# Two phase-table buffers, an earlier copy of the lag matrices, other banks for a gated unit, and one set of matrices moved to GpSimd

### What is the reference?

```python
z = rmsnorm(hs, mix_norm) @ w_in                     # u_s5, x_lru, g_lru, gates
# S5: ab = exp((lr + i*li) * dt), bb = zero-order hold of b
s[t] = ab * s[t-1] + bb @ u[t]                       # per group, 64 complex states
y    = Re(c @ s) + d_skip * u
y    = gelu(y);  y_a = (y * sigmoid(y @ w_glu + b_glu)) @ w_proj
y_b  = rglru_branch(x_lru, g_lru) @ lru_w_proj
hs   = hs + (gate0 * y_a + gate1 * y_b) @ w_out
hs   = hs + ffn(rmsnorm(hs, ffn_norm))               # dense, then top-2 of 8 experts
```

### What does the change do?

The phase table gets two buffers, alternated by block, so that the wait before it goes from the scan of the block before to that of two blocks before; the decay row, still single, is written after the table. In the first block the table's steps wait for one square each instead of for all six. The output matrices `m2` move from VectorE to GpSimd, behind the table. ScalarE copies `tapsT` before it empties the unit's bank, not after. The gated unit's second half sums in the `side` banks instead of `acc`. In the last block a warm-up of the Gelu table goes, the `zt` copy comes ahead of a Gelu, and the two TensorE pieces inside the last unit come one job earlier.

```diff
...
@@ -158,13 +159,13 @@
         m3 = place("m3", [P, GB, P], at=f)
         m1t = place("m1t", [P, GB, P], at=f)
         tapsT = place("tapsT", [GS, PADW], at=f)
-        phase = place("phase", [P, 2, GB, NC], at=f)
+        phases = place("phases", [P, 2, 2, GB, NC], at=f)
         decay = place("decay", [P, GB, NC], at=f)
         rot = place("rot", [P, GB, NC], at=f)
         rot2 = place("rot2", [P, GB, NC], at=f)
         turned = place("turned", [P, GB, NC], at=f)
         state = place("state", [P, GB, NC], at=f)
-        swapped = place("swapped", [P, GB, NC], at=f)
+        swapped = rot2
         pbuf = place("pbuf", [P, 2, 6, GB * GC], at=f)
         bx = place("bx", [P, GB, GC], at=f)
         by = place("by", [P, GB, GC], at=f)
...
@@ -301,6 +301,10 @@
         acc = ctx.enter_context(nc.psum_tensor("acc", [P, 2, 2, 512], F32))
         side = ctx.enter_context(nc.psum_tensor("side", [P, 4, 512], F32))
 
+        def glu_sums(g, i):
+
+            return side[:, 2 * i:2 * i + 2, :] if g else acc[:, i, :, :]
+
         def merge_sums(m):
 
             return (side[:, 0:2, :], side[:, 2:4, :]) if m % 2 else (acc[:, 0, :, :], acc[:, 1, :, :])
@@ -592,8 +596,8 @@
                         pool.dma_start(gw[:, r, :, :], wg[l, :, r, :, :]).then_inc(wg_landed, 16)
                     for b in range(2):
                         pool.dma_start(pbuf[:, b, :, :], s5m[l, b, :, :, :]).then_inc(pb_landed[b], 16)
-                link(g.memset(phase[:, 0, :, 0:1], 1.0))
-                link(g.memset(phase[:, 1, :, 0:1], 0.0))
+                link(g.memset(phases[:, :, 0, :, 0:1], 1.0))
+                link(g.memset(phases[:, :, 1, :, 0:1], 0.0))
                 link(g.memset(tapsT[:, 0:PADW - P], 0.0))
                 link(g.memset(decay[:, :, 0:1], 0.0))
                 for b in range(NB):
@@ -625,18 +629,19 @@
                     g.tensor_tensor(m1t[:, :, :].rearrange("p g (j h) -> p g j h", h=GC), by_group(pt1), by_group(pt2),
                                     ALU.add).then_inc(m1t_ready, 1)
 
-                    if done:
-                        pool.wait_ge(rot_ready, done)
-                    else:
+                    phase = phases[:, b % 2]
+                    if done > 1:
+                        pool.wait_ge(rot_ready, done - 1)
+                    if not done:
                         pool.wait_ge(turn_ready, 1)
                     pool.wait_ge(m1t_ready, done + 1)
-                    col1 = lambda x: x[:, gs].unsqueeze(2).to_broadcast([P, GB, NC - 1])
-                    link(g.tensor_copy(decay[:, :, 1:NC], col1(mag8)))
                     link(g.tensor_copy(phase[:, :, :, 1], turn[:, :, 0, gs]))
                     k = 1
                     for i in range(1, 7):
                         k *= 2
                         n = min(k, NC - k)
+                        if not done:
+                            pool.wait_ge(turn_ready, i + 1)
                         pair = [P, 2, GB, n]
                         br, bi = (turn[:, x, i, gs].unsqueeze(1).unsqueeze(3).to_broadcast(pair) for x in range(2))
                         z1, z2 = (x[:, 0:2 * GB * n].rearrange("p (t g c) -> p t g c", t=2, g=GB) for x in (pt1, pt2))
@@ -644,10 +649,22 @@
                         tt(z2, phase[:, :, :, 0:n], bi, ALU.mult)
                         g.tensor_tensor(phase[:, 0, :, k:k + n], z1[:, 0, :, :], z2[:, 1, :, :], ALU.subtract)
                         last = g.tensor_tensor(phase[:, 1, :, k:k + n], z1[:, 1, :, :], z2[:, 0, :, :], ALU.add)
-                        if i < 6:
-                            link(last)
-                    last.then_inc(tab_ready, 1)
+                        link(last)
+                    if done:
+                        pool.wait_ge(rot_ready, done)
+                    col1 = lambda x: x[:, gs].unsqueeze(2).to_broadcast([P, GB, NC - 1])
+                    g.tensor_copy(decay[:, :, 1:NC], col1(mag8)).then_inc(tab_ready, 1)
                     pool.wait_ge(tab_ready, done + 1)
+                    if done:
+                        pool.wait_ge(p3_done, done)
+                    w4 = [P, GB, L, GC]
+                    ab = lambda x: x[:, 1:L + 1, gs].rearrange("p j g -> p g j").unsqueeze(3).to_broadcast(w4)
+                    cb = lambda i: pbuf[:, b % 2, i, :].rearrange("p (g h) -> p g h", g=GB).unsqueeze(2).to_broadcast(w4)
+                    q4 = lambda x: x[:, :, :].rearrange("p g (j h) -> p g j h", h=GC)
+                    d4 = pt1[:, :].rearrange("p (g j h) -> p g j h", g=GB, h=GC)
+                    g.tensor_tensor(d4, ab(apr), cb(2), ALU.mult)
+                    tt(q4(m2), ab(api), cb(3), ALU.mult)
+                    g.tensor_tensor(q4(m2), q4(m2), d4, ALU.add).then_inc(m2_ready, 1)
 
             pool.wait_ge(xl_ready, 5 * DK)
             pool.wait_ge(prep_pool, 16 * 2)
@@ -837,15 +854,14 @@
 
             def s5_last(l, n):
 
-                a.activation(warm[:, :], ones[:, 0:1], ACT.Gelu_apprx_tanh)
                 act.wait_ge(p3_done, n + 1)
                 a.activation(ys[:, 1, :, :], side[:, 0, 0:GB * NC].rearrange("p (g c) -> p g c", g=GB), ACT.Copy)\
                     .then_inc(ys_ready, 1)
-                act.wait_ge(y_in, 16 * (l + 1) * MT)
-                a.activation(yt3[0:GS, :, :], yt3[0:GS, :, :], ACT.Gelu_apprx_tanh).then_inc(y1_ready, 1)
                 act.wait_ge(zt_done, l + 1)
                 a.activation(zt[0:NC, :].rearrange("c (j g h) -> c g j h", g=GB, j=L),
                              side[0:NC, 1, :].rearrange("c (g j h) -> c g j h", g=GB, j=L), ACT.Copy).then_inc(zt_ready, 1)
+                act.wait_ge(y_in, 16 * (l + 1) * MT)
+                a.activation(yt3[0:GS, :, :], yt3[0:GS, :, :], ACT.Gelu_apprx_tanh).then_inc(y1_ready, 1)
                 act.wait_ge(yz_done, l + 1)
                 a.activation(yt3[GS:P, :, :].rearrange("p (b j) c -> p b (j c)", b=2), side[GS:P, 2:4, 0:L // 2 * NC],
                              ACT.Gelu_apprx_tanh).then_inc(y1_ready, 1)
@@ -861,6 +877,12 @@
                     kind, m = KIND[k]
                     if k >= 10 and k % 6 == 4:
                         s5_back(l, (k - 10) // 6)
+                    b, part = slot_of(k)
+                    if part == 0:
+                        n = l * NB + b
+                        act.wait_ge(taps_done, n + 1)
+                        a.activation(tapsT[:, PADW - P:PADW], side[0:GS, 2, TAPS:TAPS + P], ACT.Copy)\
+                            .then_inc(taps_ready, 1)
                     if l or k > 2:
                         arrived(u0 + k)
                     src = acc[:, k % 2, :, 0:TH]
@@ -895,9 +917,6 @@
                         continue
                     n = l * NB + b
                     if part == 0:
-                        act.wait_ge(taps_done, n + 1)
-                        a.activation(tapsT[:, PADW - P:PADW], side[0:GS, 2, TAPS:TAPS + P], ACT.Copy)\
-                            .then_inc(taps_ready, 1)
                         act.wait_ge(p1_done, n + 1)
                         a.activation(m1[:, :, :], side[:, 0, :].rearrange("p (g s) -> p g s", g=GB), ACT.Copy)\
                             .then_inc(m_act, 1)
@@ -932,8 +951,8 @@
                             act.wait_ge(y2_ready, n - 1)
                         if v == 0 and i == 0:
                             act.wait_ge(ybl_ready, (l + 1) * MT)
-                        a.activation(live(l, gt[:, i, :]), summed(l, acc[:, i, :, :]), ACT.Sigmoid,
-                                     bias=col("b_glu", l, 2 * v + i)).then_inc(acc_free[i], 1)
+                        a.activation(live(l, gt[:, i, :]), summed(l, glu_sums(v, i)), ACT.Sigmoid,
+                                     bias=col("b_glu", l, 2 * v + i)).then_inc((side_free if v else acc_free)[i], 1)
                     for i in range(2):
                         act.wait_ge(y2_ready, l * MT + 2 * v + i + 1)
                         a.activation(y2h[:, 2 * v + i, AT0[l]:T], ft[:, i, AT0[l]:T], ACT.Copy).then_inc(y2h_ready, 1)
@@ -1277,22 +1296,12 @@
                                                           in1=side[:, 1, i * P:(i + 1) * P], op0=ALU.mult, op1=ALU.add)
                         last.then_inc(m_dve, 1)
 
-                        if n:
-                            dve.wait_ge(p3_done, n)
-                        gs = slice(l * GROUPS + b * GB, l * GROUPS + (b + 1) * GB)
-                        w4 = [P, GB, L, GC]
-                        ab = lambda x: x[:, 1:L + 1, gs].rearrange("p j g -> p g j").unsqueeze(3).to_broadcast(w4)
-                        cb = lambda i: pbuf[:, b % 2, i, :].rearrange("p (g h) -> p g h", g=GB).unsqueeze(2).to_broadcast(w4)
-                        q4 = lambda x: x[:, :, :].rearrange("p g (j h) -> p g j h", h=GC)
-                        d4 = dt1[:, :].rearrange("p (g j h) -> p g j h", g=GB, h=GC)
-                        tt(d4, ab(apr), cb(2), ALU.mult)
-                        link(tt(q4(m2), ab(api), cb(3), ALU.mult))
```

(31 more changed lines are left out.)

### What does the profiler show before the change?

The page is one execution under the profiler, slowest core; times in us unless marked ns, Lnnn a source line. Parts: engine busy times, 40 slices in busy tenths (PEclk is TensorE's granted clock), DMA queues, the critical chain, the costliest instruction groups (busy, mean ns, idle before and its releaser), DMA issues. The chain is left out here.

```text
span 1781.3 us, 26935 instructions
## 1 busy us (share of the span) xinstructions
PE 1656.2 (93%) x10652; PEld 1474.0 (83%) x10652; DVE 1017.9 (57%) x1286; ACT 778.5 (44%) x949; POOL 361.5 (20%) x662
## 2 busy tenths in 40 slices
PE   5799989989999999998999989979999999999992
PEld 5798989989999999998887768757888777777872
DVE  7767375543332333324657656358656866965985
ACT  4254363233221222223353452237545755755772
POOL 7667550020000000004577620020000000000001
PEclk9899999999999999998999999989999999999996
DMA  4522222455223222224532222339856966976994
GB/s 158 115 80 79 77 66 84 144 183 207 83 95 95 84 88 89 95 84 138 123 92 77 76 74 83 108 119 414 306 195 237 376 225 233 384 260 221 366 368 159
DMA packets 99444, 291.24 MB, mean 163 GB/s; under 512 B 27376, under 2 KB 27504, under 8 KB 99200
## 3 DMA queue, kind: packets, MB, share of 16 engines
q1 hardware_dynamic: 84624, 245.43, 40.5%
q0 software_dynamic: 9504, 33.60, 5.3%
q10 hardware_dynamic: 5200, 10.64, 1.8%
HBM read 261.39 MB, written 28.24 MB: 163 GB/s over the span
## 5 line engine op out<-in xcount | busy, mean ns | idle before, releaser
L1728 PE MATMUL acc<-xh,wh 128*128 128x264 f32 (+1 forms) x1584 | 377.6, 308 | 6.1 <-DVEq L1364 2.2
L1144 DVE TENSOR_TENSOR mwl<-mraw,mwh 128x1024 fp32r<-128x1024 f32 x288 | 337.7, 1220 | 73.1 <-ACT mwh L1039 72.3
L1728 PE MATMUL acc<-xl,wh 128*128 128x264 f32 (+1 forms) x1584 | 369.7, 303 | 0.0
L1728 PE MATMUL acc<-xh,wl 128*128 128x264 f32 (+1 forms) x1584 | 368.7, 303 | 0.0
L1144 DVE TENSOR_TENSOR wl<-raw,wh 128x1024 fp32r<-128x1024 f32 x164 | 203.1, 1239 | 209.5 <-ACT wh L732 208.8
L1039 ACT ACTIVATE mwh<-mraw 128x1024 fp32r<-128x1024 f32 x288 | 288.3, 1053 | 62.2 <-PE acc L1993 32.9
L1728 PEld LDWEIGHTS acc<-xh,wh 128*128 128x128 f32 x1584 | 257.9, 191 | 21.3 <-issue 3.8
L1728 PEld LDWEIGHTS acc<-xh,wl 128*128 128x128 f32 x1584 | 256.0, 191 | 9.9
L1728 PEld LDWEIGHTS acc<-xl,wh 128*128 128x128 f32 x1584 | 256.3, 190 | 9.3
L732 ACT ACTIVATE wh<-raw 128x1024 fp32r<-128x1024 f32 x164 | 172.1, 1050 | 143.7 <-PE acc L1728 141.1
L1991 PE MATMUL acc<-mwh,xth 128*128 128x512 f32 x432 | 171.2, 396 | 8.0 <-ACT ytok L1105 5.4
(11 more groups left out here) (399 smaller groups left out, 2621.9 us busy)
## 6 DMA issues: line engine op xcount, KB each, us to landing
mraw<-in_W SPq DMA_DIRECT2D x288, 512.0 KB, 5.2
raw<-in_W SPq DMA_DIRECT2D x164, 512.0 KB, 3.5
xg_d<-zero POOLq DMA_DIRECT2D x15, 512.0 KB, 9.8
yg_d<-ytok POOLq DMA_DIRECT2D x9, 512.0 KB, 5.1
xt<-xg_d POOLq DMA_DIRECT2D x8, 512.0 KB, 8.3
pbuf<-in_s5m POOLq DMA_DIRECT2D x16, 192.0 KB, 3.2
yg_d<-zero POOLq DMA_DIRECT2D x5, 512.0 KB, 20.7
hs<-in_xT SPq DMA_DIRECT2D x8, 264.0 KB, 8.4
```

What stands on the lines that cost most here:

```text
L1144: return v.tensor_tensor(out, a, b, op)
L1728: ins = mm(out, w, x[:, t0:t1], start=first and i == 0, stop=last and i == 2)
```

### How fast was the old version?

| what | value |
|---|---|
| median of 3 runs (lowest, highest) | 1785.05 us (1782.38, 1790.06) |
| profiled execution, its time and its span | 1782.8 us, 1781.3 us |
| TensorE busy | 1656.2 us (93%) |
| VectorE busy | 1017.9 us (57%) |
| ScalarE busy | 778.5 us (44%) |
| GpSimd busy | 361.5 us (20%) |
| mean granted TensorE clock | 0.971 |

### Did it help?

The kernel takes 1756.24 us (median of 4 runs, 1755.63 to 1756.83) against 1784.55 us before. The profiled execution spans 1754.0 us.

The account below looks back on a forecast made before the run. TensorE, busy 93% of the span, was taken to bound the kernel. Savings of 6.5 (copy) + 5 (gated unit) + 3 + 2 (scans) - 3 (fuller GpSimd, slower VectorE) = 13.5 us gave 1771.5 us, range 1763 to 1782.

Parts of the forecast that it names:

- The term for the scans: TensorE's 18.6 us of scan waits: 3 us saved in the first block, 2 us elsewhere, 3 us taken back.
- 3 us in the first block: First block's scan: a table following the squares one by one comes about 3 us earlier, its own 10.7 us remaining.
- 2 us elsewhere: Scan waits other than the first block's longest, 8.7 us: 2 us saved.
- a GpSimd that becomes nearly full: Output matrices on GpSimd, 3.9 us a block: 3 us back for that and for slower VectorE instructions beside it.
- slack: Block beside the recurrence: GpSimd had only 3.11 us of waiting before its table, against 3.9 us of new work.
- a forecast of 3.9 us: Output products' matrices on GpSimd: three instructions of 512 columns at about 1.31 us, 3.9 us a block.
- The strongest way to a slower kernel: GpSimd falls behind; 14 later blocks pay about 1.5 us each, 21 us lost against 16.5, near 1790 us; slower 0.08.
- The copy of the lag matrices: TensorE's 8.6 us wait for ScalarE's copy: with the copy before the bank's emptying, about 6.5 us go.
- The gated unit: TensorE's 6.0 us wait for the sigmoids before the second half: other banks avoid it, 5 us counted.
- the removed table warm-up: Counted within the gated unit's 5 us: removing the table warm-up gives a little back.

Follow-up runs that it names:

- the first experiments: Kernel before with one change each: lag-matrix copy 1777.18 us, gated unit's banks 1775.11, scans' part 1773.05, spare products in the first block's wait 1781.63; kernel before 1783.14.

### Why was the prediction too small?

It forecast 13.5 us less and 1771.5 us; the kernel took 1756.24 us against 1784.55 us, 28 us less. The direction and the places were right. The term for the scans was mis-sized by 8 us, more than half of what was missing; TensorE's busy time, which had no term, fell by 6.9 us.

**The scans, the term that failed.** The forecast gave them 2 us net: 3 us in the first block, 2 us elsewhere, less 3 us for a GpSimd that becomes nearly full. Put into the kernel before by itself, this part took 1773.05 us against 1783.14 us, 10.1 us less; TensorE's wait for VectorE's state fell from 18.6 to 7.6 us, 5.4 us of that in the first block and 5.6 us in the later ones. All three terms were off.

- First block: the forecast kept the table's own duration of 10.7 us, which was right (11.1 us after the change), but started it only about 3 us earlier, with the squares at 54.1 us. Its first step copies the phase and needs no square: it started at 53.09 instead of 57.92 us, 4.8 us earlier. VectorE begins to turn at 64.26 instead of 68.67 us, and its state is ready at 70.5 instead of 75.6 us, 5.1 us earlier. The 8.7 us wait became 0.7 us before the output products and 3.2 us before the input products, the latter for `m3` (the spread lag matrices), which VectorE forms behind the squares.
- Later blocks: the forecast read GpSimd's 3.11 us wait before its table, beside the recurrence, as slack that the output matrices would use up. In the blocks where VectorE waits for the table, it was lateness. With the copy of the lag matrices moved alone, so that TensorE arrives earlier, VectorE waited 8.7 us for tables in the later blocks; with the whole change except the matrices' move it waited 2.4 us there. GpSimd's own wait for the scan, 32.0 us in 14 blocks before, is gone after the change; how much of this the second buffer brings and how much the later decay row was not run apart.
- GpSimd nearly full, for which 3 us were taken off. It became fuller, 427.6 us busy instead of 361.5 us, and the output matrices cost 65.1 us for 16 blocks, 4.1 us each against a forecast of 3.9 us. In the later blocks that cost is seen: VectorE waits 6.0 us for tables there with the matrices on GpSimd and 2.4 us with them back on VectorE, and TensorE 9.0 and 5.7 us for the state, in one profile of each. What the forecast left out is what the move gives back: in the first block TensorE's output products start at 70.57 us with it and at 72.44 us without it. On the whole the two nearly cancel: with the matrices back on VectorE and everything else of the change kept, the kernel took 1755.08 us, the same. The strongest way to a slower kernel, late tables in 14 blocks, came about in three of them, 6.0 us of VectorE's waiting in all.

That move could not help VectorE much. Its own three products took 34.1 us over 16 blocks (11.0, 11.6 and 11.5 us), yet its busy time is 1008.1 us with the move and 1021.3 us without it, only 13.2 us less. Its scans beside a busier GpSimd went from 816 to 1188 ns each, 6 us over the 16 blocks; with the matrices back on VectorE they took 891 ns. The Trainium skill, "SBUF — State Buffer", section "Who interferes with whom", says that a VectorE instruction with two SBUF inputs contends with a GpSimd instruction that reads SBUF. The trace agrees in direction: the scan reads two tiles of SBUF.

**The copy of the lag matrices, forecast at 6.5 us.** Alone it gave 6.0 us (1777.18 against 1783.14 us). Of its 8.6 us of waiting 8.2 us went, and 3.1 us came back as other waits, 2.0 us of them in the first block, where the late table hid the gain. That step was sized rightly.

**The gated unit, forecast at 5 us.** Alone, the new banks gave 8.0 us (1775.11 against 1783.14 us; 5 to 11 us by the interval), where 6.0 us of waits went. The forecast took 1 us off for the removed table warm-up; with the old warm-up and order put back into the changed kernel it took 1760.41 us, so the tail does not cost and may gain, but its runs spread over 6.4 us and the size stays open.

**The sum.** 6.0 + 8.0 + 10.1 us for the parts alone make 24.1 of the 28 us. The rest is the tail, or parts that hid each other when alone, such as the copy and the first block's table, or noise: the interval of the whole change reaches down to 25 us, and those of the parts are 4 to 6 us wide. No run separates these. In the trace of the whole change TensorE's waits are 20.7 us shorter: 8.2 us of that are the copy's, 6.0 us the sigmoids', 5.7 us the scans' (18.6 us before, 9.7 and 3.2 us after). The scans' share is smaller there than alone, because TensorE, no longer held up by the copy, gets to the state earlier; with the copy alone that is the 3.1 us that came back.

**The clock, which the forecast left out.** The span fell by 27.3 us, of which TensorE's busy time for the same 10652 products is 6.9 us; its mean granted clock is 0.975 instead of 0.971. From 70 to 84 us, that is in the later part of the first block's wait and the 8 us behind it, the clock was at its lower level, 1.2 GHz (0.51 granted). After the change it is at the higher there, 2.4 GHz (1.00 granted), but the new 3.2 us wait has a stretch of its own at the lower level, 0.51 granted from 59 to 66 us. That a pause brings the clock down is also what the Trainium skill says, "TensorE: Matmul & The Clock Gate", section "HAM oscillation — how this bites in real kernels"; the trace agrees at this place. Filling that wait with spare products, with nothing else changed, raised the clock from 70 to 84 us to 0.88, and the kernel took 1781.63 us against 1783.14 us (ratio 0.9992, 0.9981 to 1.0003): at most 3.4 us less, and no gain is shown. So shorter waits and a better clock came together. The four runs after the change have mean granted clocks of 0.975 to 0.978, 15 of the kernel before 0.969 to 0.975; that the shorter waits are what raised the clock, and that the clock is a cause of its own for the 6.9 us, is argued from this, not shown.

### What carries over to other kernels?

A helper engine's wait for a buffer is not slack if its product arrives just when the consumer asks for it: look at what the consumer waits for next, since a second buffer there lets the product be made ahead of that wait. When a table follows its inputs step by step, ask which input its first step needs; here it needed none of the squares. A change of several parts whose waits lie in the same stretches is best sized by running each part alone: the forecasts for the copy and the gated unit were within 3 us of their runs, that for the scans was off by 8. Moving work from one engine to another can make some waits shorter and others longer; here they nearly cancelled (1755.08 and 1756.24 us), and only the run with that move alone taken back showed it.

### What was not expected of the hardware?

Runs of one kernel differ, and on the whole with the granted clock. Of the kernel before, 15 runs beside the first experiments took 1778.23 us at a mean granted clock of 0.975 to 1786.97 us at 0.969, though two at 0.974 took over 1783 us. A gain of a few microseconds in TensorE's pauses is of the size of this spread, and a single profile cannot show it.
